# Pairs of split blocks behind six light ones, rounded four steps ahead, in a hybrid decoder layer

**Profiler page.** How to read it: one execution, slowest core, us unless ns; L and a number is a source line. 1 busy time by engine, 2 the same in 40 slices (tenths; PEclk the granted TensorE clock), 3 DMA queues, 4 the chain that set the end, 5 groups by cost and what they waited for, 6 DMA issues and landing times.

```text
span 1044.3 us, 13722 instructions; the slowest of 8 cores (1032.1 to 1044.3 us)
## 1 busy us (share of the span) xinstructions
PE 842.7 (81%) x5638; PEld 433.7 (42%) x5638; DVE 289.5 (28%) x594; ACT 238.7 (23%) x376; POOL 295.3 (28%) x456
## 2 busy tenths in 40 slices
PE   8878999999999999999998867666666667666664
PEld 6736666667666665566553312111111111111111
DVE  5632534446624434533343212000000000000012
ACT  4222534343533433434342001000000000000000
POOL 2116353445333515363422002222222222200000
PEclk9989899999999999999999998999999999999998
DMA  8899899988899899989999999999999999999997
GB/s 266 293 307 336 278 313 289 344 284 296 295 324 320 303 314 325 335 291 332 330 320 336 335 338 339 342 342 334 345 331 344 344 327 344 343 329 329 332 348 289
DMA packets 47663, 335.87 MB, mean 322 GB/s; under 512 B 5296, under 2 KB 6384, under 8 KB 8048
## 3 DMA queue, kind: packets, MB, share of 16 engines
q1 hardware_dynamic: 47600, 334.98, 95.6%
HBM read 329.90 MB, written 5.06 MB: 321 GB/s over the span
## 4 chain that ended last, share of the span: by engine, by line
PE 48%; DMA 44%; DVE 3%; issue 3%; ACT 2%; SPq 1%; POOL 1%; ACTq 0%; POOLq 0%; DVEq 0%
DMA w_raw<-in_weights 44%; PE acc L684 23%; PE grp L695 7%; PE grp L696 6%; PE grp L697 6%; PE turned L716 2%; PE ssd L803 1%; PE ssd L773 1%; ACT L906 1%; PE ssd L793 1%; DVE w_low L997 0%; ACT w_high L851 0%; PE ssd L758 0%; PE ssd L765 0%; PE ssd L740 0%
## 5 line engine op out<-in xcount | busy, mean ns | idle before, releaser
L684 PE MATMUL acc<-w_raw,x 128*36 128x512 f32 (+1 forms) x704 | 170.7, 600 | 90.3 <-DMA w_raw<-in_weights 85.9
L1318 POOL TENSOR_TENSOR w_low<-w_raw,w_high 128x384 fp32r<-128x384 f32 x81 | 117.9, 1463 | 262.6 <-ACT w_high L851 262.6
L695 PE MATMUL grp<-x_pack,w_high 128*128 128x258 f32 x640 | 186.5, 291 | 5.0 <-DVE w_low L997 5.0
L696 PE MATMUL grp<-x_pack,w_high 128*128 128x258 f32 x640 | 182.7, 285 | 0.0
L697 PE MATMUL grp<-x_pack,w_low 128*128 128x258 f32 x640 | 180.8, 282 | 0.0
L684 PE MATMUL acc<-w_raw,x_back 128*50 128x512 f32 x704 | 165.9, 611 | 0.0
L695 PEld LDWEIGHTS grp<-x_pack,w_high 128*128 128x128 f32 x640 | 121.1, 189 | 32.7 <-issue 25.2
L997 DVE TENSOR_TENSOR w_low<-w_raw,w_high 128x640 fp32r<-128x640 f32 x81 | 79.3, 982 | 196.4 <-ACT w_high L851 195.4
L851 ACT ACTIVATE w_high<-w_raw 128x1024 fp32r<-128x1024 f32 x81 | 83.2, 1054 | 193.0 <-DMA w_raw<-in_weights 187.8
L697 PEld LDWEIGHTS grp<-x_pack,w_low 128*128 128x128 f32 x640 | 122.8, 192 | 0.0
L684 PE MATMUL acc<-w_raw,hidden 128*36 128x512 f32 x344 | 84.7, 599 | 46.7 <-DMA w_raw<-in_weights 46.7
(11 more groups left out here) (209 smaller groups left out, 716.4 us busy)
## 6 DMA issues: line engine op xcount, KB each, us to landing
w_raw<-in_weights SPq DMA_DIRECT2D x306, 1024.0 KB, 12.9
w_raw<-in_weights SPq DMA_DIRECT2D x3, 768.0 KB, 19.8
x_raw<-in_x SPq DMA_DIRECT2D x4, 516.0 KB, 9.7
state_s<-in_state SPq DMA_DIRECT2D x1, 2048.0 KB, 13.9
out_ssm_p<-state_p SPq DMA_DIRECT2D x1, 2048.0 KB, 20.5
out_ssm_s<-state_s SPq DMA_DIRECT2D x1, 2048.0 KB, 21.3
w_raw<-in_weights SPq DMA_DIRECT2D x2, 512.0 KB, 11.2
constants<-in_constants SPq DMA_DIRECT2D x1, 396.0 KB, 15.5
```

The lines of the kernel that those rows point to most:

```text
L684: ins = pe.matmul(acc_of(n)[at:at + slab_tokens(n), 0:cols], standing(kind, i, k), raw[:, place_of(s), j * cols:(j + 1) * cols], start=k < ...
L695: pe.matmul(out, whi[:, SPLITS[s] % HIGHS, c], x_pack[:, k, 0, :], start=first, stop=False)
L696: pe.matmul(out, whi[:, SPLITS[s] % HIGHS, c], x_pack[:, k, 1, :], start=False, stop=False)
L1318: pool.tensor_tensor(wlo[:, place_of(s), part], raw[:, place_of(s), part], whi[:, SPLITS[s] % HIGHS, part].bitcast(F32), ALU.subtract).the ...
```

**Timings so far.**

- median of 3 runs: 1065.22 us (1057.14 to 1068.08)
- profiled execution, its own time: 1046.04 us
- its span: 1044.3 us on the slowest core (the others 1032.1 to 1042.5)
- TensorE's granted clock: 0.976 to 0.984 of full speed
- PE busy: 842.7 us (81%)
- DVE, ACT, POOL busy: 289.5, 238.7, 295.3 us
- DMA: 335.87 MB, mean 322 GB/s
- chain that ended last: PE 48%, DMA 44%, DVE 3%, issue 3%

**Computes.**

```python
proj = x @ w_in                                  # 2048 -> z | xBC | dt | pool | gate
z, xbc, dt_raw, pool_in, gate_raw = split(proj)
xbc = silu(causal_dwconv(xbc, conv state))       # width 4
xs, bm, cm = split(xbc)
y = ssd_scan(xs, softplus(dt_raw + dt_bias), -exp(a_log), bm, cm, state) + d_skip * xs
y_a = gated_rmsnorm(y, z, norm_w) @ w_br         # 4096 -> 2048
y_b = pool_mix(pool_in, pool state)              # means over 2/4/8/16 tokens, 512x512 maps
g_a, g_b = split(sigmoid(gate_raw + b_gate))
x1 = layer_norm(ALPHA * x + (g_a * y_a + g_b * y_b) @ w_out)
h = causal_dwconv(x1 @ w_up, ffn state)          # 2048 -> 11008, width 3
x2 = layer_norm(ALPHA * x1 + (silu(h_gate) * h_value) @ w_down)
```

**Change tried.** The order of the blocks is no longer dealt out slab by slab. The first split slab (4 blocks) stands bare at the start; from then on six light blocks and two split blocks alternate, whatever slab they belong to, until both lists end (36 split and 108 light blocks). The second B slab comes after the x slab 3 instead of before it, the light slabs have an order of their own, and the last gate slab moves behind, between the pool maps and the last branch slabs. Split steps are rounded four steps ahead instead of seven. A light slab's stage of TensorE that falls on a split step is put off to the last of the row of split steps, which may now be four long.

```diff
-LEAD = 7
+LEAD = 4
...
-RUNS = (
-    (B_SLAB, ()),
-    (X_SLAB, (("c", 0), ("c", 1), ("z", 0), ("gate", 0))),
-    (X_SLAB + 1, (("gate", 1), ("pool", 0), ("z", 1))),
-    (X_SLAB + 2, (("gate", 2), ("pool", 1), ("z", 2))),
-    (B_SLAB + 1, (("branch", 0),)),
-    (X_SLAB + 3, (("z", 3), ("gate", 3))),
-    (X_SLAB + 4, (("pool", 2), ("gate", 4), ("z", 4))),
-    (X_SLAB + 5, (("z", 5), ("branch", 1), ("gate", 5))),
-    (X_SLAB + 6, (("pool", 3), ("gate", 6), ("z", 6))),
-    (X_SLAB + 7, (("gate", 7), ("z", 7), ("branch", 2))),
-)
-BEHIND_GROUPS = (*(("poolw", r) for r in range(4)), ("branch", 3), ("branch", 4))
+SPLIT_ORDER = (B_SLAB, X_SLAB, X_SLAB + 1, X_SLAB + 2, X_SLAB + 3, B_SLAB + 1, X_SLAB + 4, X_SLAB + 5, X_SLAB + 6, X_SLAB + 7)
+LIGHT_ORDER = (
+    ("c", 0), ("c", 1), ("z", 0), ("gate", 0), ("pool", 0), ("z", 1), ("gate", 1), ("pool", 1), ("z", 2),
+    ("gate", 2), ("z", 3), ("pool", 2), ("branch", 0), ("gate", 3), ("z", 4), ("pool", 3), ("gate", 4),
+    ("branch", 1), ("z", 5), ("gate", 5), ("z", 6), ("gate", 6), ("z", 7), ("branch", 2))
+PER_SPLIT = 3
+BEHIND_GROUPS = (*(("poolw", r) for r in range(4)), ("gate", 7), ("branch", 3), ("branch", 4))
...
-for _i, _parts in RUNS:
-    _split = _slabs("z", _i)
-    _light = [b for part in _parts for b in _slabs(*part)]
-    if _i == X_SLAB:
-        BLOCKS.extend(_light[:7])
-        _light = _light[7:]
-    for _n, _b in enumerate(_split):
-        BLOCKS.append(_b)
-        BLOCKS.extend(_light[len(_light) * _n // len(_split):len(_light) * (_n + 1) // len(_split)])
+_split = [b for i in SPLIT_ORDER for b in _slabs("z", i)]
+_light = [b for part in LIGHT_ORDER for b in _slabs(*part)]
+_bare = KT * WIDE // SLOT
+BLOCKS.extend(_split[:_bare])
+for _n in range(0, len(_split) - _bare, 2):
+    BLOCKS.extend(_light[PER_SPLIT * _n:PER_SPLIT * (_n + 2)])
+    BLOCKS.extend(_split[_bare + _n:_bare + _n + 2])
...
-        if engine == "pe" and stage[0] not in FULL_WIDTH and slot in SPLIT_STEPS and slot + 1 in SPLIT_STEPS:
-            slot += 1
+        if engine == "pe" and stage[0] not in FULL_WIDTH and slot in SPLIT_STEPS:
+            while slot + 1 in SPLIT_STEPS:
+                slot += 1
```

More of the change, by code:

```diff
@@ L108, in _slabs @@
     return range(first, len(SLOTS))
-for _i, _parts in RUNS:
-    _split = _slabs("z", _i)
-    _light = [b for part in _parts for b in _slabs(*part)]
-    if _i == X_SLAB:
-        BLOCKS.extend(_light[:7])
-        _light = _light[7:]
-    for _n, _b in enumerate(_split):
-        BLOCKS.append(_b)
-        BLOCKS.extend(_light[len(_light) * _n // len(_split):len(_light) * (_n + 1) // len(_split)])
+_split = [b for i in SPLIT_ORDER for b in _slabs("z", i)]
[5 more added lines that the diff above has]
+    BLOCKS.extend(_split[_bare + _n:_bare + _n + 2])
+assert len(_light) == PER_SPLIT * (len(_split) - _bare)
 _behind = len(SLOTS)
@@ L181 @@
 B_BEFORE = {4: 0, 5: 1, 6: 2, 7: 2}
-SPLIT_SLABS = [SLAB_OF["z", i] for i, _ in RUNS]
+SPLIT_SLABS = [SLAB_OF["z", i] for i in SPLIT_ORDER]
 ORDER = {n: o for o, n in enumerate(SPLIT_SLABS)}
```

**Outcome.** Change in run time: -0.76%.

The kernel after took 1049.49 us (median of 18 runs; 1045.91 to 1076.92), the kernel before 1060.32 us beside it: a ratio of 0.9924 with a 95% interval of 0.9900 to 0.9949, about 8 us faster (0.0076 x 1060.32). Medians here are of all runs of a kernel, and every ratio leaves out the runs in which the cores of one die showed a lower clock, so that two medians can differ by more (here 10.8 us) than the ratio says. The profiled execution of the kernel before (1046.04 us) was quicker than all 18 of its timed ones, that of the kernel after (1051.53 us) lay in the middle of its own; so spans of the two traces aren't to be subtracted, and the traces are read here for their waits.

What follows compares the result with a forecast made beforehand. Up to about 560 us neither DMA nor TensorE was taken as saturated; coupling through ScalarE's in-order waits cost time. Of at most 38 us, a bit over a third was expected back: 1065 - 14 = 1051 us, range 1032 to 1070.

Steps and rivals of the forecast that it cites:

- The bound on what could be had: Between 50 and 550 us: these bytes need 462 of 500 us at full rate, so at most some 38 us.
- ScalarE stands before a block that hasn't landed, and others wait behind it: Up to about 560 us: ScalarE's rounding waits 174.4 us in 30 waits; stages queued behind start late, then TensorE.
- The even mix removes the slow stretch: At 200 to 300 us: two split blocks in eight remove the stretch at 303 GB/s beside one at 333.
- The cost of the burst: Where light steps pass quickly: four steps rounded in a burst, so a few waits for low parts appear; not priced separately.
- a bit over a third of 38 us: Up to about 560 us: the part of the lost transfer rate expected back, 14 us.
- The way to the other side: At 18 pairs: roundings collide with VectorE and GpSimd, some 25 us lost, 10 regained: 1080 us; slower by over 1%: 0.13.

**Why the prediction was right in direction, and where the sum was off.**

**Main cause of the measured outcome.** The change is a gain and a loss, both by way of ScalarE's program. Rounding four steps ahead instead of seven is the gain: alone, in the old order of blocks, it made the kernel 1.2% faster (ratio 0.9877, interval 0.9807 to 0.9947). The new order alone, with the lead left at seven, made it 4.0% slower (1.0403). Together they gave 0.9924, 8 us. In the combination TensorE stands still before pairs of split blocks, where it is to transpose a finished light slab (its turn) and needs ScalarE's copy of that slab, which is queued behind the pair's four roundings. With nothing changed but that such a turn stands behind the pair, the kernel took 1024.81 us, 0.9781 of the kernel before (interval 0.9754 to 0.9809).

**The bound on what could be had: it held.** The prediction read 312 GB/s between 50 and 550 us against 338 where transfers alone bind, and put the most that could be gained at some 38 us. With the waits before the pairs removed, 327 GB/s flowed in that stretch and the kernel was 2.2% faster, some 23 us (0.0219 x 1048.86, the kernel before beside it), inside that bound. No kernel here reached 338 over that stretch, so whether all of it can be had isn't shown.

**ScalarE stands before a block that hasn't landed, and others wait behind it: right.** With the lead of four ScalarE's wait for transfers fell from 174.4 to 57.3 us. The Trainium skill says the same of the order, in Perfetto Trace Analysis, Tensor Engine Instruction: ScalarE, VectorE and GpSimd take their instructions strictly in order. The trace agrees: in the kernel after, one copy of 0.58 us started at 338.01 us, only when the last rounding ahead of it was at its end (338.10 by its record), though TensorE had done with the slab at about 329.2 us, an estimate (it ran dry at 332.66 us, four light steps of 0.86 us later). A table load and an activation of b, 2.4 us together, stood in the same queue.

**"The even mix removes the slow stretch": the step that failed.** The prediction counted the new order as part of the gain, by way of the slow transfers at 200 to 300 us. That stretch did go from 303 to 318 GB/s on the slowest core, and about half of it came with the lead alone (311). But a slow stretch appeared at 500 to 550 us, 308 GB/s against 326 before, and from 50 to 550 us together it was 313 GB/s against 312. With the old order and a lead of four these two were 337 and 325 GB/s. The slow end is there with the turns moved behind the pairs too (289 to 322 GB/s on the eight cores), and its cause stays open. With the lead left at seven the new order costs 4.0%; at a lead of four no cost and no gain of the order is clear of the noise, and one split block behind three light ones (0.9888, 0.9844 to 0.9931) is no slower than two behind six. A likely reason for the cost at seven: TensorE runs twelve light steps of 0.86 us in 10.3 us; at 338 GB/s some 3.3 blocks of 1.05 MB arrive in that time, which is 6.6 steps. So in each light stretch of six blocks TensorE eats into what has landed, and a rounding that asks for blocks far ahead meets the missing transfer then. That arithmetic is an explanation from the rows; what the runs show is that a lead of seven and this order don't go together (292 GB/s, clock 0.95 from 50 to 550 us on the slowest core).

**The cost of the burst: right in kind, wrong in place and in size.** Foreseen were "a few waits for low parts", from four roundings in a row. Waits for low parts were 2.3 us between 50 and 550 us on the slowest core, and at most 9.5 us on any core up to 640 us. What the burst cost was the copy behind it: 19.8 + 4.3 = 24.1 us in seven waits of TensorE, all just before a pair, against 11.5 + 5.9 = 17.4 us in eleven shorter waits before and 5.2 us with the lead alone. The granted clock from 50 to 550 us was 0.97 with the change, 0.98 before and 1.00 with the lead alone. In the program this could be seen without a trace: a light slab that ends five steps ahead of a pair has its copy, and TensorE's turn, put at the last light step, and ScalarE's program has the roundings of the pair at the four steps up to it, each ahead of that step's stages.

**The size.** Forecast were 14 us from 1065.22; measured were 8 us from 1060.32. The forecast gave better than even odds to a gain of over 1%, and 0.8% fell short of that. That 1051 us lies so near 1049.49 is partly luck: 0.9924 of the 1065.22 us that the forecast started from is 1057 us, and the median of the kernel before came out at 1060.32 over 18 runs, where three had given 1065.22. The term that was mis-sized is the return of the lost transfer rate, "a bit over a third of 38 us": the lead alone gave 13 us (0.0123 x 1048.86), and the combination only 8 us, with the waits before the pairs in it, which had no price in that term. Removing them was worth 1.4 points of the ratio (0.9924 to 0.9781; a point is 0.01).

**The way to the other side.** A collision of the burst with VectorE and GpSimd was named, worth 25 us at 18 pairs. A collision came, with ScalarE's copies instead, and at seven pairs on the slowest core. With a lead of seven in place of four the kernel did end up past the one before, by some 40 us, but moving the turns behind the pairs took back only 1 point of those 4.

**What stays open.** Moving the last gate slab alone wasn't tried, so its share isn't known. That the pairs at a lead of four are worse than the old order at a lead of four is likely (0.9924 and 0.9955 in two comparisons, against 0.9877), but the intervals overlap. The turns weren't moved in the old order; there TensorE waited only 5.2 us before turns at a lead of four, so less could be had. The new order with the turns moved (0.9781, up to 0.9809) lies below the old order at a lead of four (0.9877, from 0.9807), which suggests that the order is worth something once the turns are out of the way, but the intervals touch. The cost of a lead of seven in the new order isn't mainly in the turns before the pairs: with these deferred the kernel still took 1.0308 of the one before, while TensorE waited 33.7 us for copies at turns inside the light stretch, up to 12.4 us at a time. Whether those waits are the whole of it wasn't tried.

**What to carry to other kernels.**

Where one engine runs, in order, both a look-ahead stage (here rounding, which waits for a transfer) and a small stage that another engine needs now (here a copy of 0.58 us), ask for each place in the plan what stands ahead of the small one, and what that waits for. Order of work and look-ahead are one setting: changing the order with the old look-ahead of seven steps cost 4.0%, changing the look-ahead to four with the old order brought 1.2%. Where a consumer needn't have the small stage's result at once, move the consumer behind work that is ready; here TensorE's waits for low parts grew from 2.3 to 6.7 us, and the kernel still gained 1.4 points.

**What the runs showed of the hardware.**

A standstill of TensorE is paid twice. After the wait of 6.02 us at 332.66 us the granted clock was 0.50, its lower level of 1.2 GHz, from 338 to 344 us, and 1.00 again from 345 us. Over 50 to 530 us the eight cores of the change had granted clocks of 0.97 and 0.98, those of the kernel with the waits before the pairs removed 0.99 and 1.00, and those of the new order at a lead of seven 0.95 and 0.96. The Trainium skill (TensorE: Matmul & The Clock Gate, Part 1) says that an idle array goes to 1.2 GHz and a busy one back to 2.4 GHz; the trace agrees, at both levels.

The sum of an engine's waits says little about their price. ScalarE waited 57.3 us for transfers in the change and 79.2 us with the new lead in the old order, which was no slower; it waited 92.6 us in the slowest kernel of the study and 174.4 us in the kernel before, which was 4% quicker than that. What ranked the kernels was which of TensorE's stages stood behind such a wait.
